# Shared keys and values made inside the last mixer, with head norms by small sums per token

**Trace summary.** One profiled execution on the slowest core, in us unless ns is written; L12 is line 12 of the kernel. 1 busy time (PEld: TensorE's weight loads), 2 busy tenths in 40 slices (PEclk: granted clock), 3 DMA queues, 4 the chain that ended last, 5 costly groups with the idle time before them and its releaser, 6 DMA issues.

```text
span 1836.2 us, 30802 instructions
## 1 busy us (share of the span) xinstructions
PE 1683.2 (92%) x12728; PEld 1340.8 (73%) x12745; DVE 962.0 (52%) x1561; ACT 693.6 (38%) x1024; POOL 49.3 (3%) x53
## 2 busy tenths in 40 slices
PE   6998989887887878899999899999899998999998
PEld 6987866554545655788888678887788876568887
DVE  4786451111111111666678666666866667746665
ACT  5444441011100101444452264445444454445443
POOL 2000000000000000200002200000000000000000
PEclk9999999999999999999999999999999999899999
DMA  9644369999999999555543045654445643025560
GB/s 303 202 142 149 115 235 423 429 428 429 429 428 429 428 428 394 188 188 170 190 161 115 1 133 188 206 185 136 146 158 200 204 162 115 24 69 172 194 206 23
DMA packets 167979, 409.50 MB, mean 223 GB/s; under 512 B 5351, under 2 KB 137598, under 8 KB 155628
## 3 DMA queue, kind: packets, MB, share of 16 engines
q1 hardware_dynamic: 166048, 404.54, 59.0%
q0 software_dynamic: 1632, 4.01, 0.8%
q10 hardware_dynamic: 236, 0.06, 0.0%
HBM read 407.54 MB, written 1.05 MB: 223 GB/s over the span
## 4 chain that ended last, share of the span: by engine, by line
PE 68%; DMA 19%; DVE 8%; ACT 3%; issue 1%; SPq 0%; ACTq 0%; DVEq 0%
PE bank L1066 18%; DMA odd_expert<-in_w_up_dram 15%; PE bank L1068 9%; PE bank L552 9%; PE bank L554 9%; PE bank L553 9%; DMA odd_expert<-in_w_gate_dram 4%; PE bank L880 3%; PE bank L1050 2%; DVE wlo L1665 2%; PE bank L668 2%; PE bank L694 1%; DVE prob L1928 1%; PE bank L905 1%; ACT whi L1240 1%; PE bank L564 1%
## 5 line engine op out<-in xcount | busy, mean ns | idle before, releaser
L1066 PE MATMUL bank<-x,whi 128*128 128x512 f32 x1408 | 501.3, 400 | 5.3 <-DVE wlo L1665 4.1
L1068 PE MATMUL bank<-x,wlo 128*128 128x256 f32 x1408 | 395.8, 281 | 0.0
L1066 PEld LDWEIGHTS bank<-x,whi 128*128 128x128 f32 x1408 | 265.2, 188 | 73.6 <-DVE wlo L1665 4.4
L2174 DVE TENSOR_TENSOR wlo<-raw,whi 128x2048 fp32r<-128x2048 f32 x120 | 273.9, 2311 | 34.3 <-ACT whi L1542 28.7
L1068 PEld LDWEIGHTS bank<-x,wlo 128*128 128x128 f32 x1408 | 266.6, 189 | 1.5
L1542 ACT ACTIVATE whi<-raw 128x2048 fp32r<-128x2048 f32 x120 | 225.3, 1912 | 60.3 <-PE bank L554 60.3
L1665 DVE TENSOR_TENSOR wlo<-raw,whi 128x2048 fp32r<-128x2048 f32 x67 | 152.7, 2288 | 67.2 <-ACT whi L1240 66.6
L1240 ACT ACTIVATE whi<-raw 128x2048 fp32r<-128x2048 f32 x67 | 127.1, 1909 | 50.9 <-PE bank L554 43.8
L552 PE MATMUL bank<-whi,hh_hi 128*128 128x512 f32 x352 | 138.4, 393 | 0.0
L554 PE MATMUL bank<-wlo,hh_hi 128*128 128x512 f32 x352 | 137.7, 391 | 0.0
L553 PE MATMUL bank<-whi,hh_lo 128*128 128x512 f32 x352 | 137.2, 390 | 0.0
(11 more groups left out here) (305 smaller groups left out, 2354.8 us busy)
## 6 DMA issues: line engine op xcount, KB each, us to landing
raw<-in_ffn_w_gate_dram SPq DMA_DIRECT2D x44, 1024.0 KB, 5.3
raw<-in_ffn_w_up_dram SPq DMA_DIRECT2D x44, 1024.0 KB, 6.4
raw<-in_ffn_w_down_dram SPq DMA_DIRECT2D x44, 1024.0 KB, 5.9
raw<-in_w_gate_dram SPq DMA_DIRECT2D x16, 2048.0 KB, 21.4
raw<-in_w_up_dram SPq DMA_DIRECT2D x16, 2048.0 KB, 24.7
raw<-in_w_down_dram SPq DMA_DIRECT2D x16, 2048.0 KB, 24.9
odd_expert<-in_w_gate_dram SPq DMA_DIRECT2D x16, 2048.0 KB, 26.3
odd_expert<-in_w_up_dram SPq DMA_DIRECT2D x16, 2048.0 KB, 26.4
```

Source lines behind the costliest of these rows:

```text
L1066: pe.matmul(bank[:, :], hi[:, k, :], x_both[x][:, k, :, :].rearrange("p b n -> p (b n)"), start=k == 0, stop=False, skip_group_check=True)
L1068: mm = pe.matmul(bank[:, 0:TOK], lo[:, k, :], xhi[x][:, k, :], start=False, stop=k == KT - 1, skip_group_check=True)
L2174: dve.tensor_tensor(wlo[:, c0_ % SPLIT, :], raw[:, c0_ % RAW, :], whi[:, c0_ % SPLIT, :].bitcast(F32), ALU.subtract).then_inc(lo_ready, 1)
```

**Old kernel.**

| | before |
|---|---|
| time, median of 3 | 1833.65 us (1831.34 to 1838.87) |
| profiled execution, its own time | 1838.21 us |
| its span | 1836.2 us |
| PE busy | 1683.2 us, 92% |
| DVE busy | 962.0 us, 52% |
| ACT busy | 693.6 us, 38% |
| read from HBM | 407.54 MB, 223 GB/s over the span |

**Computes.**

```python
def shared_moba_kv(h, positions, kv_norm_g, w_kv, k_norm_g):
    k, v = jnp.split(rms_norm_2(h, kv_norm_g) @ w_kv, 2, axis=-1)          # 1024 x 1536
    k = partial_rope(rms_norm_2(k.reshape(B, S, 12, 64), k_norm_g), positions)
    ...
# layer 1:
shared_kv = shared_moba_kv(h, ...)                 # of h BEFORE the feed-forward stage
h = h + 0.5 * swiglu(rms_norm_2(h, ffn1_norm_g[1]), ffn1_w_gate[1], ffn1_w_up[1], ffn1_w_down[1])
hn = rms_norm_2(h, mix_norm_g[1])
u = hn @ b_w_in[0]                                 # 768 columns of queries, 256 of memory queries
q = partial_rope(rms_norm_2(u[..., :768].reshape(B, S, 12, 64), b_q_norm_g[0]), positions)
primary = causal attention of q on the shared keys and values, 12 heads of 64
mem_out = memory attention of the last 256 columns, 4 heads of 64
h = h + concat([primary, mem_out]) @ w_o[1]
h = h + 0.5 * swiglu(rms_norm_2(h, ffn2_norm_g[1]), ...)
```

**Patch.** The three key chunks and three value chunks move out of their own stage into the last mixer. The x buffer for them (buffer 1) is filled at the start of the feed-forward stage and kept through it; the mixer's own goes to buffer 0. In the mixer seven chunks (query and key by turns, then memory queries) are made in order, followed by one value chunk; the other two value chunks are made inside the attention, at steps 2 and 5. The head norm of queries and keys now sums squares per token: small matmuls with tokens on partitions and two columns of `blk64` give eight sums per token, root and reciprocal act on 128x8, the scales are spread to 128x512, turned by four transposes into a PSUM bank, and multiplied in last, after the rotation. The matmuls on zeros of this mixer's chunks and of its attention are gone. Two semaphores of the first block are merged with others.

```diff
-    cols("w_kv_2", None, 6)
     starts["ffn2"] = len(plan)
     ffn("ffn1_w_gate_2", "ffn1_w_up_2", "ffn1_w_down_2", 1)
+    for i in range(3):
+        cols("b_w_in_2", 0, 1, CW * i)
+        cols("w_kv_2", None, 1, CW * i)
     cols("b_w_in_2", 0, 1, CW * 3)
-    cols("b_w_in_2", 0, 3)
+    cols("w_kv_2", None, 3, CW * 3)
...
 # TensorE
+                    if first:
+                        x_ready()
+                        clear()
...
             turn(xn, (xn_ready, 18))
-            c0 = ffn_starts[1] + 3 * PAIRS
-            linear_cols(c0, 1, True)
             turn(xn, (xn_ready, 18))
-            linear_cols(c0 + 1, 1)
...
-            swiglu(2, 0)
+            swiglu(2, 0, late_clear=True)
             keep_busy(16, ps[7])
             turn(xn, (xn_ready, 20))
             c0 = ffn_starts[2] + 3 * PAIRS
...
+            def token_sums(i):
+                pe.wait_ge(sq_ready, hs + i + 1)
+                for tt in range(TT):
+                    for j in range(2):
+                        mm = pe.matmul(ps[6][:, 4 * tt + 2 * j:4 * tt + 2 * j + 2],
+                                       qk_sq[i % 2][:, j * TOK + tt * P:j * TOK + tt * P + P], blk64[:, 0:65:64],
+                                       start=True, stop=True, skip_group_check=True)
+                mm.then_inc(hs_done, 1)
+            def rotated(i):
+                pe.wait_ge(evac_a, evac_count[c0 + i][1])
+                heads = (qb_t, kb_t)[i % 2][:, i // 2 * 2:i // 2 * 2 + 2, :]
+                pe.matmul(ps[4][:, :], rot, heads.rearrange("p a b -> p (a b)"), start=True, stop=True).then_inc(rot_done, 1)
+            def token_scales(i):
+                pe.wait_ge(hr_ready, i + 1)
+                if i >= 1:
+                    pe.wait_ge(rope_done, i)
+                for j in range(2):
+                    for tt in range(TT):
+                        mm = pe.transpose(ps[7][:, j * TOK + tt * P:j * TOK + tt * P + P],
+                                          qk_scale[:, (2 * tt + j) * P:(2 * tt + j) * P + P], ident)
+                mm.then_inc(hb_done, 1)
+            for i in range(7):
+                if i == 1:
+                    x_ready()
+                linear_cols(c0 + i, i % 2, i == 0)
+                if i >= 2:
+                    token_scales(i - 2)
+                if i >= 1:
+                    token_sums(i - 1)
+                    rotated(i - 1)
+            linear_rows(c0 + 7, 1)
+            token_scales(5)
+            token_sums(6)
             def beside_heads(step):
                 if step == 0:
-                    rotate(qb_t[:, 2:4, :], hs + 3)
-                    keep_busy(8, spare)
-                    head_sums()
-                    keep_busy(16, spare)
...
-                if 2 <= step < 16:
-                    keep_busy(2, spare)
+                    token_scales(6)
+                    pe.wait_ge(hms_ready, hs + 7)
+                if step == 2:
+                    linear_rows(c0 + 8, 1)
+                    pe.wait_ge(hn_ready, hs + 1)
+                    pe.wait_ge(evac_a, evac_count[c0 + 7][1])
...
+                if step == 5:
+                    linear_rows(c0 + 9, 1)
...
 # ScalarE
+            def query_or_key(i, dst, gain):
+                used(c0 + i)
+                if i >= 2:
+                    act.wait_ge(hs_done, hs + i - 1)
+                act.activation(qk_sq[i % 2], linear_bank(c0 + i)[:, :], ACT.Square).then_inc(sq_ready, 1)
+                act.activation(dst, bank_rows(c0 + i), ACT.Copy,
+                               scale=cols[:, G_HEAD + gain:G_HEAD + gain + 1]).then_inc(evac_a, 1)
+            def token_root():
+                act.wait_ge(hms_ready, n["hs"] + 1)
+                act.activation(krt[:, 0:8], kms[:, 0:8], ACT.Sqrt).then_inc(hrt_ready, 1)
...
+            swiglu(2, beside_first=lambda: split_turned(1, G_KV))
...
 # VectorE
+            def token_means():
+                dve.wait_ge(hs_done, n["hs"] + 1)
+                dve.tensor_scalar(kms[:, 0:8], ps[6][:, 0:8], 1.0 / 64, RMS_EPS, ALU.mult, ALU.add).then_inc(hms_ready, 1)
+            def token_scales():
+                dve.wait_ge(hrt_ready, n["hs"] + 1)
+                link(dve.reciprocal(krs[:, 0:8], krt[:, 0:8]))
+                dve.tensor_copy(qk_scale.rearrange("p (s d) -> p s d", s=8),
+                                krs[:, 0:8].unsqueeze(2).broadcast_to([P, 8, 64])).then_inc(hr_ready, 1)
+            def rope(qk):
+                dve.wait_ge(rot_done, n["rot"] + 1)
+                dve.tensor_tensor(qk_turned, ps[4][:, :].rearrange("p (a b) -> p a b", a=2),
+                                  sin_t.unsqueeze(1).broadcast_to([P, 2, TOK]), ALU.mult)
+            def rope_sum(qk):
+                link(dve.tensor_tensor(qk, qk, cos_t.unsqueeze(1).broadcast_to([P, 2, TOK]), ALU.mult))
+                link(dve.tensor_tensor(qk, qk, qk_turned, ALU.add))
+            def scaled(i, qk):
+                dve.wait_ge(hb_done, i + 1)
+                dve.tensor_tensor(qk, qk, ps[7][:, :].rearrange("p (a b) -> p a b", a=2),
+                                  ALU.mult).then_inc(rope_done if i < 6 else hn_ready, 1)
```

More of the change, by code:

```diff
@@ L237, in build @@
         qb_t = area(4096, 6, TOK)
+        qk_sq, qk_turned, qk_scale = [area(1024, 512), area(1536, 512)], area(2048, 2, TOK), area(2560, 512)
         at = [0]
@@ L285, in build @@
         cols_t, cols_ready, zero_ready = sem("cols_t"), sem("cols_ready"), sem("zero_ready")
-        bn_ready, bn_root, wt_done, wt_ready, vn_ready, sp_done, sgu_done = [sem(n) for n in (
-            "bn_ready", "bn_root", "wt_done", "wt_ready", "vn_ready", "sp_done", "sgu_done")]
+        wt_done, wt_ready, vn_ready, sp_done, sgu_done = [sem(n) for n in (
+            "wt_done", "wt_ready", "vn_ready", "sp_done", "sgu_done")]
         lam_ready, lam_exp, o_ss, o_ms, o_rt, mixed_ready = [sem(n) for n in (
@@ L304, in build @@
         rope_done = sem("rope_done")
+        hr_ready, hb_done = sem("hr_ready"), sem("hb_done")
         diag_ready, diag_used, tap_done = [sem(n) for n in (
@@ L326, in build @@
         linear = [c for c in range(n_chunks) if c not in in_ffn]
-        kv_at = starts["ffn1"] + 3 * PAIRS
-        act_evac = set(range(0, 4)) | set(range(22, 26)) | set(range(kv_at + 3, kv_at + 6))
+        last_mix = starts["ffn2"] + 3 * PAIRS
+        act_evac = set(range(0, 4)) | set(range(22, 26)) | set(range(last_mix, last_mix + 10))
         evac_count, seen = {}, {"a": 0, "v": 0}
@@ L388, in build @@
         SPARE = {}
-        for phase, c in ((0, starts["ffn0"] + 3 * PAIRS + 8), (1, starts["ffn2"] + 3 * PAIRS + 5)):
+        for phase, c in ((0, starts["ffn0"] + 3 * PAIRS + 8), (1, last_mix + 6)):
             SPARE[phase] = [linear.index(c + i) % 4 for i in range(2)]
         WIDE_TURNS = (1, 2, 3, 4, 5, 6, 7, 8, 10, 11)
-        MIXED_TURN = 2
+        MIXED_TURN, KV_TURN = 2, 9
         def fill_bank(fill):
+            if fill // 4 == KV_TURN:
+                return ps[fill % 4]
             if fill // 4 == MIXED_TURN:
@@ L547, in _ @@
         def _(pe):
-            n = {"turn": 0, "unit": 0, "head": 0, "out": 0, "hs": 0, "rot": 0}
+            n = {"turn": 0, "fresh": 0, "unit": 0, "head": 0, "out": 0, "hs": 0, "rot": 0}
             def split_product(dst, a_hi, a_lo, b_hi, b_lo, first, last):
@@ L571, in turn @@
                     pe.wait_ge(sem_, rows_written)
-                ahead = min(fills, 4 if first // 4 in WIDE_TURNS else 2)
-                if first:
-                    pe.wait_ge(xlo_ready, first)
+                ahead = min(fills, 4 if first // 4 in WIDE_TURNS + (KV_TURN,) else 2)
+                if first // 4 != KV_TURN:
+                    n["fresh"] = first + fills - KT // 2
+                    if first:
+                        pe.wait_ge(xlo_ready, first)
                 for i in range(ahead):
@@ L593, in x_part @@
                 if fresh and k % 2 == 0:
-                    pe.wait_ge(xlo_ready, n["turn"] - KT // 2 + k // 2 + 1)
+                    pe.wait_ge(xlo_ready, n["fresh"] + k // 2 + 1)
             def linear_rows(c, x, fresh=False):
@@ L1052, in tap_group, with swiglu, clear @@
                 mm.then_inc(diag_used, 1)
-            def swiglu(q, x, before_last=None):
+            def swiglu(q, x, before_last=None, late_clear=False):
                 s, b = ffn_starts[q], FT * q
-                for bank in range(4):
-                    pe.matmul(ps[bank][:, :], zeros[:, 0:P], zeros[:, :], start=True, stop=False, skip_group_check=True)
+                def clear():
+                    for bank in range(4):
+                        pe.matmul(ps[bank][:, :], zeros[:, 0:P], zeros[:, :], start=True, stop=False, skip_group_check=True)
                 def gate_or_up(slot, j, bank, fresh):
@@ L1070, in gate_or_up, with pair @@
                     return mm
-                def pair(i, phase, last):
+                def pair(i, phase, last, first=False):
                     cb = s + 3 * i
@@ L1099, in pair @@
```

(159 more changed lines are left out.)

**After the run.** About level: a run takes 0.4% less time than it did.

The changed kernel takes 1827.49 us (median of 13 runs, 1824.96 to 1832.45), the kernel before 1833.94 us in the same series (13 runs, 1831.24 to 1838.87). The ratio is 0.996, with a 95% interval of 0.995 to 0.997: faster by 0.4%, some 6.4 us, where 30 us were forecast. The profiled execution has a span of 1825.9 us.

The account below looks back on a forecast made before the run. The prediction took TensorE to bind the mixer's chunks after the change, where VectorE had set the pace. Its terms, -51 for the removed stage, +4 feed-forward and +17 mixer, gave -30 us: 1804 us, 8 in 10 between 1793 and 1819.

Parts of the forecast that it names:

- The removed stage: Separate key and value stage before the feed-forward stage: its removal was to save 50.8 us, booked as 51.
- 4 us back in the feed-forward stage: Feed-forward stage: 2 us for 16 more transposes and 2 us for splitting the second x buffer.
- The second set of transposes and the split of the second x buffer: Feed-forward stage, ahead of the first product and first hidden tile: put at 2 us each.
- The mixer up to the attention: Last mixer, eight chunks ahead of the attention: TensorE binds, 59 us in all.
- The failed term: Last mixer after eight chunks: attention about 34 us, two chunks inside 12, pipeline filling 2, tail 8.4.
- all 0.54 us of zeros: Attention steps: each of 16 steps of 2.6 us loses its whole 0.54 us of zeros, about 34 us.
- the tail of 8.4 us: End of the last mixer's attention, ahead of the output product: 8.4 us added to the sixteen steps.
- The named danger: Attention without zeros: clock falls, steps take 4.65 us, about 1841 us; within 0.5% had 0.03, slower 0.02.
- its likeliest case: Whole kernel: -30 us to 1804 us, without a clock fall in attention; faster by over 0.5% had 0.95.

**Why the prediction was wrong by 23 us.**

The prediction was 1804 us, between 1793 and 1819; the time was 1827.49 us, faster than before but outside the range.

**The removed stage was sized rightly.** The forecast had 51 us less for the separate key and value stage and 4 us back in the feed-forward stage, 47 in all. The traces show 48.7 us. The second set of transposes and the split of the second x buffer hardly showed: TensorE waits 1.17 us once among the stage's first products, for a chunk's split, and then the buffer is filled beside the products.

**The mixer up to the attention was sized rightly.** The forecast was that TensorE would bind, at some 7.7 us a chunk by its terms, 59 us for eight chunks. It was 59.5 us, with a chunk every 7.94 us, and TensorE was busy for 59.89 of 60 us. The 512-wide reciprocals of 3.35 us are gone; the one on 128x8 takes 0.20 us.

**The attention was not.** The failed term is the 56 us from the end of those chunks to the output product: sixteen steps at full clock, two chunks, 2 us to fill the pipeline and the tail. It took 78.1 us. Two things make it up. The sum had no wait for the preparation of output weights, although the change places it among the heads, at steps 3 and 6 (in lines of the change that the diff above leaves out). The copy of turned probabilities, needed at 1559.6 us, stood on ScalarE behind 3.70 us of rounding, and TensorE stood still for 4.17 us. The splitting of the same chunks on VectorE then held it up for another 1.46 us, and at step 3 one chunk had done so for 2.36 us.

And the clock went with it. After the long wait the granted clock was 0.50 from about 1564 to 1602 us, so that a step of the heads took 3.88 us, where the same heads at 1.00 took 2.58. That is the main cause of the small gain: with nothing changed but that the last two output chunks are rounded and split after the attention and not at step 6, the clock stayed at 1.00 in the later heads, the attention was 19.3 us shorter, and the kernel took 1808.66 us, 0.9863 of the kernel before (0.9843 to 0.9884) instead of 0.996. Of the 19.3 us, 3.6 are the first wait and 15.7 came after it, of which 1.46 are the second wait. With the chunk of step 3 moved too, the last value product came another 4.4 us sooner. So the rest of the sum holds once the waits and the low clock are gone: with all three chunks moved, the attention ended some 114 us after the first product (an estimate: 111.2 us to the last value product, and the 2.8 us from there to the output product in the kernel before), where 115 were forecast.

**Two smaller terms were wrong and cancelled, which was luck.** The forecast took all 0.54 us of zeros out of each step and had 2.1 us left. Three steps of heads without zeros took 2.58 us each at the full clock. In the kernel before, taking the zeros out shortened the stretch from the third value product to the last by 1.0 us in all, since without them TensorE waits at several of these steps, up to 0.78 us at a time. Against this, the tail of 8.4 us (1607.74 to 1616.13 us before) already holds the value products of the last four of the sixteen heads, which the sixteen steps count again.

**The named danger came, but missing zeros did not set it off.** The prediction said that with the zeros gone the clock might fall in the attention, to 1841 us, and gave a time within 0.5% of the kernel before, which is what came, a chance of 3% and a loss 2%; it kept the price out of its likeliest case and of its range. The fall that it pointed to, at 1571 us of the kernel before, came with zeros in place, right behind a wait of 2.39 us. With the zeros of its attention taken out that kernel held 1.00 in the profiled run from 1568 us to the end of the attention, though it had been low just before; one run in four was some 20 us longer, at a mean clock of 0.966 and not 0.98, and has no trace. So without zeros the clock need not fall in the heads; whether it was low there in the long run is not shown. What the zeros did here is to shorten a low stretch once it was there: with them put back into the later steps, and the idle stretch left, the clock was back after some 7 us and not 38, and the kernel took 1817.84 us. Zeros in the idle stretches and in the steps took 1814.95 us with the clock at 1.00 throughout. The mixer was still 5.3 us longer than with the last two chunks moved and no zeros: 3.7 us of it by the sixth value product, where the preparation holds the heads up, and 1.6 us behind it. Filling only the two idle stretches behind ScalarE's rounding won nothing (1826.29 us): the next wait, for VectorE's splitting, became 2.41 us long, and the clock was 0.50 behind it.

The Trainium skill, on the page "TensorE: Matmul & The Clock Gate", section "HAM oscillation — how this bites in real kernels", tells of waits for a DMA between groups of matmuls, after which the next group starts at the lower clock. The traces show the same for waits on other engines: 0.50 after the wait of 4.17 us, and 0.57 at the start of the output product when that had to wait 4.69 us for its first chunk. The same page, section "Architectural detail: the array is 16× 32×32, not 1× 128×128", has ScalarE's queue as strictly first in, first out. The trace agrees with this too, by the copy at 1563.29 us behind two roundings.

What stays open: a wait of 2.36 us at step 3 was followed by a clock of 0.50 in two kernels (the changed one, and the one with two chunks prepared late), and a wait of 2.37 us there by 1.00 in another (zeros only in later steps), though the three have the same program up to step 6. A wait of 1.5 us for a head norm, ahead of the later heads, was followed by 1.00 in the kernel before and by 0.50 in the same kernel without its attention's zeros. With zeros only in the idle stretches there was also a low stretch at the start of the attention, from about 1530 to 1536 us, with TensorE busy for 3.67 of the 4 us in which it began. What sets these apart was not tried. Idle stretches of 2.41 to 4.69 us behind the last value chunk were each followed by the lower clock; shorter ones and that of step 3 had either outcome.

**What to carry to other kernels.**

When background work of an in-order engine (rounding the next weights) is placed among short dependent steps, count who waits behind it; put it where the waiting engine has long work of its own queued, or behind the chain. Price an idle gap of TensorE at its length plus what comes behind it at the lower clock: here 3.6 us and 15.7, a second wait of 1.46 us included. If a diff takes filler matmuls away, ask first whether an idle gap is left, and do not book their whole length as won: in the kernel before, with the clock at 1.00 with and without them, 30.0 us of heads became 29.0. A diff that moves work between engines is to be read for every engine, since the lines that cost most here were ScalarE's.

**What the runs showed of the hardware that was not expected.**

TensorE stayed at the lower clock for some 38 us although it was busy for nearly all of them: from 1564 to 1602 us it was busy for 36.54 of 38 us, with the small products and transposes of the attention. With two 512-wide matmuls on zeros in each step the clock was back after some 7 us. The low stretch after step 3 ended while the last value chunk was made: 0.50 from 1544 to 1548 us, 0.67 to 1552 us, then 1.00. At the full clock heads without zeros held it at 1.00 with TensorE busy for only 3.12 of 4 us (the kernel before without its attention's zeros). So in these traces the same mix of work held the full clock and was slow to regain it.
